# Feed-forward stage: the low parts of the weights are subtracted on GpSimd, the modulation work is loaded and summed elsewhere

**Trace summary.** The page is one execution under the profiler, slowest core; times in us unless marked ns, Lnnn a source line. Parts: engine busy times, 40 slices in busy tenths (PEclk is TensorE's granted clock), DMA queues, the critical chain, the costliest instruction groups (busy, mean ns, idle before and its releaser), DMA issues.

```text
span 2531.3 us, 33848 instructions
## 1 busy us (share of the span) xinstructions
PE 2433.8 (96%) x11563; PEld 1493.3 (59%) x11563; DVE 1436.1 (57%) x2831; ACT 872.5 (34%) x1385; POOL 1052.2 (42%) x727
## 2 busy tenths in 40 slices
PE   8999999998887988999999999999999999999999
PEld 6887777666765866544554444444444456666665
DVE  4422455356456464643595898222222289999998
ACT  3312223232212123222313555544445443333332
POOL 0001111010000002000188888888888356578886
PEclk9999799999998989999999999999999999999999
DMA  6330100255435251294244666766667799999998
GB/s 198 67 69 9 43 14 8 75 167 156 121 114 136 84 165 50 67 345 154 82 84 80 150 150 152 155 153 150 150 151 153 223 342 392 370 364 370 367 372 289
DMA packets 443845, 426.51 MB, mean 168 GB/s; under 512 B 104808, under 2 KB 359912, under 8 KB 443632
## 3 DMA queue, kind: packets, MB, share of 16 engines
q1 hardware_dynamic: 365936, 358.01, 44.4%
q0 software_dynamic: 77824, 67.41, 12.1%
HBM read 364.28 MB, written 61.05 MB: 168 GB/s over the span
## 4 chain that ended last, share of the span: by engine, by line
PE 84%; DVE 8%; DMA 3%; ACT 3%; issue 2%; SPq 1%; POOL 0%; DVEq 0%; ACTq 0%; POOLq 0%
PE psum L1476 9%; PE psum L1477 9%; PE psum L1478 9%; PE psum L1500 7%; PE psum L1501 7%; PE psum L1499 7%; PE psum L1251 6%; PE psum L896 5%; PE psum L1457 4%; DMA low<-in_w_up 3%; DVE arena L2227 3%; PE psum L1208 2%; PE psum L1210 2%; PE psum L1209 2%; PE psum L1111 1%
## 5 line engine op out<-in xcount | busy, mean ns | idle before, releaser
L793 POOL DMA_INDIRECT dense_gates<-arena x384 | 607.9, 1583 | 151.7 <-issue 116.7
L1476 PE MATMUL psum<-arena 128*128 128x512 bf16 x1024 | 389.4, 380 | 0.0
L1478 PE MATMUL psum<-arena 128*128 128x512 bf16 x1024 | 387.2, 378 | 0.0
L1477 PE MATMUL psum<-arena 128*128 128x512 bf16 x1024 | 386.6, 378 | 0.0
L2517 DVE TENSOR_TENSOR arena<-arena,psum 128x1024 bf16<-128x1024 f32 x124 | 151.5, 1221 | 352.0 <-ACT psum L1846 351.3
L1499 PE MATMUL psum<-arena,low 128*128 128x384 bf16 x1024 | 333.8, 326 | 0.0
L1501 PE MATMUL psum<-arena,low 128*128 128x384 bf16 x1024 | 333.8, 326 | 0.0
L1500 PE MATMUL psum<-arena,low 128*128 128x384 bf16 x1024 | 333.8, 326 | 0.0
L773 POOL TENSOR_TENSOR arena<-arena 128x512 f32<-128x512 f32 x25 | 31.6, 1282 | 710.3 <-ACT arena L1750 440.2
L1208 PE MATMUL psum<-split 128*128 128x512 f32 x528 | 217.5, 412 | 59.7 <-DVE split L2202 35.0
L1862 ACT ACTIVATE low<-low 128x1024 bf16<-128x1024 f32 x128 | 135.3, 1057 | 296.0 <-PE psum L1501 272.5
(11 more groups left out here) (375 smaller groups left out, 3907.2 us busy)
## 6 DMA issues: line engine op xcount, KB each, us to landing
arena<-in_uT SPq DMA_DIRECT2D x128, 512.0 KB, 4.5
low<-in_v SPq DMA_DIRECT2D x128, 512.0 KB, 5.4
gelu_spill<-cst SPq DMA_DIRECT2D x128, 256.0 KB, 3.3
arena<-in_ada_w SPq DMA_DIRECT2D x12, 2048.0 KB, 8.1
dense_gates<-arena SPq DMA_DIRECT2D x4, 6144.0 KB, 39.9
arena<-gelu_spill SPq DMA_DIRECT2D x128, 192.0 KB, 5.6
arena<-dense_gates SPq DMA_DIRECT2D x128, 192.0 KB, 6.9
low<-in_w_in SPq DMA_DIRECT2D x20, 1024.0 KB, 7.2
```

The costliest lines, as they stand in the source:

```text
L793: pool.indirect_dma_start(gate_cells, bass.IndirectOffsetOnAxis(ap=cell_of[:, n:n + 1], axis=0), gate_of[:, n:n + 1], None, compute_op=ALU ...
L1476: mm(psum[:, bank, :], hi[:, c, :], h2hi[:, c, :], start=c == 0, stop=False)
L1477: mm(psum[:, bank, :], hi[:, c, :], h2lo[:, c, :], start=False, stop=False)
L1478: last = mm(psum[:, bank, :], lo[:, c, :], h2hi[:, c, :], start=False, stop=c == DC - 1)
```

**Starting point.**

| what | value |
|---|---|
| time, median of 3 runs (lowest to highest) | 2531.97 us (2531.41 to 2532.28) |
| the profiled execution: its own time, its span | 2533.1 us, 2531.3 us |
| mean granted TensorE clock, share of full speed | 0.977 |
| busy over the span: PE, DVE, ACT, POOL | 96%, 57%, 34%, 42% |
| feed-forward matmuls in the trace: first and last start | 530.0 us, 978.2 us |
| busy in 780 to 830 us: PE, DVE, ACT, POOL | 36.37, 27.98, 11.68, 0.00 us |

**Computes.**

```python
def swiglu(x, w_gate, w_up, w_down):
    return (jax.nn.silu(x @ w_gate) * (x @ w_up)) @ w_down

# first block, D_MODEL = 1024, D_FF = 2816
    h = h + swiglu(rmsnorm(h, ffn_norm_w[l]), w_gate[l], w_up[l], w_down[l])
# second block
    c_act = jax.nn.silu(c)
    mod = c_act @ ada_w[l] + ada_b[l]          # 1024 x 6144
    shift1, scale1, gate1, shift2, scale2, gate2 = jnp.split(mod, N_MOD, axis=-1)
```

**Change tried.**

`split_low` moves from VectorE to GpSimd. The loads of the modulation tiles and their waits move from the SyncE queue to the GpSimd queue. The work of the modulation tiles becomes a generator, from which one to four operations are taken after each item. ScalarE splits the next weight ahead of its other work of an item. The rotary tables (`angles`, `table`) and the load of the positions come earlier.

```diff
+        def mod_steps(i):
+            what, q, k = ITEMS_F[i]
+            return {"g": 2, "u": 1, "down": 4 if q < 2 else 0}[what]
...
-            def load_ada(k):
-                if k >= 2:
-                    sp.wait_ge(S["mod_acc"], k - 1)
-                sp.dma_start(ada[k % 2][:, :, :], aw[:, :, k * MOD_W:(k + 1) * MOD_W]).then_inc(S[f"ada_in{k % 2}"], 16)
...
             for e in range(len(ITEMS_F) // 2):
                 what, q, k = ITEMS_F[2 * e]
-                if what == "g" and k % 2 and 3 <= k and n_ada < 11:
-                    load_ada(n_ada)
-                    n_ada += 1
...
                 load_raw(e)
...
+            def load_ada(k):
+                pool.dma_start(ada[k % 2][:, :, :], aw[:, :, k * MOD_W:(k + 1) * MOD_W]).then_inc(S[f"ada_in{k % 2}"], 16)
...
+            for k in range(2):
+                load_ada(k)
             for c in range(1, DC - 1):
                 add_square([sqf[:, i, :] for i in range(DC)], c, "sq_ready", DC + c + 1)
+
+            def split_low(i):
+                pool.wait_ge(S["fw_hi"], i + 1)
+                if i >= SPLITS:
+                    pool.wait_ge(S["ffn_ps"], i + 1 - SPLITS)
+                n = chunks_of(i)
+                pool.tensor_tensor(fwl[i % SPLITS][:, 0:n], raw[i // 2 % RAWS][:, i % 2, 0:n], fwh[i % SPLITS][:, 0:n],
+                                   ALU.subtract).then_inc(S["fw_lo"], 1)
+
+            pool.wait_ge(S["out_done"], DC)
+            n_ada, made = 2, 0
+            for i in range(len(ITEMS_F)):
+                split_low(i)
+                if i >= SPLITS + 1:
+                    made += mod_steps(i - SPLITS - 1)
+                if n_ada < MODS * P // MOD_W and made >= 10 * (n_ada - 1):
+                    pool.wait_ge(S["mod_acc"], n_ada - 1)
+                    load_ada(n_ada)
+                    n_ada += 1
...
             for i, (what, q, k) in enumerate(ITEMS_F):
+                ahead = i + SPLITS
+                if ahead < len(ITEMS_F) and not ends_part(what, q, k):
+                    split_high(ahead)
                 if what == "g":
                     act.wait_ge(S["ffn_hid"], 3 * k + 1)
                     f_(sil[:, k % 2, :], sil[:, k % 2, :], ACT.Silu).then_inc(S["ffn_sil"], 1)
...
-                if i + SPLITS < len(ITEMS_F):
-                    split_high(i + SPLITS)
+                if ends_part(what, q, k):
+                    split_high(ahead)
...
-                if i + SPLITS < len(ITEMS_F):
-                    split_low(i + SPLITS)
-                if what == "u":
...
-                    if k % 2 == 0 or k == FC - 1:
-                        mod_tile((k + 1) // 2)
+                if last:
+                    hidden_low(k, q)
+                if what == "u" and not last:
+                    hidden_low(k, q)
+                for _ in range(mod_steps(i)):
+                    next(steps, None)
+                if what == "down" and q == 1 and k == DC - 1:
+                    for _ in steps:
+                        pass
```

More of the change, by code:

```diff
@@ L574, in _ @@
                 fill(F_OUT + k, halves(F_OUT + k, wo[:, :, k * 512:(k + 1) * 512]), "g_lvE", len(ITEMS))
-            aw = io["ada_w"].rearrange("(c p) n -> p c n", p=P)
-            def load_ada(k):
-                if k >= 2:
-                    sp.wait_ge(S["mod_acc"], k - 1)
-                sp.dma_start(ada[k % 2][:, :, :], aw[:, :, k * MOD_W:(k + 1) * MOD_W]).then_inc(S[f"ada_in{k % 2}"], 16)
[L583 to L586, removed]
             wg = io["w_gate"].rearrange("(c p) n -> p c n", p=P)
@@ L603, in load_raw @@
                     sp.dma_start(raw[e % RAWS][:, j, 0:n], src).then_inc(S[f"landed{e % RAWS}"], 16)
-            n_ada = 2
             for e in range(len(ITEMS_F) // 2):
                 what, q, k = ITEMS_F[2 * e]
-                if what == "g" and k % 2 and 3 <= k and n_ada < 11:
-                    load_ada(n_ada)
-                    n_ada += 1
-                elif what == "down" and q == 2 and k == 0:
-                    load_ada(n_ada)
-                    n_ada += 1
                 load_raw(e)
-                if what == "g" and k == 10:
+                if what == "g" and k == 2:
                     sp.dma_start(posi.bitcast(I32), io["positions"].rearrange("(o t) -> o t", o=1).to_broadcast([P, SEC])).then_inc(S["table_in"], 16)
-            assert n_ada == MODS * P // MOD_W
             w2 = io["w_in2"].rearrange("(c p) n -> p c n", p=P)
@@ L773, in add_square @@
                 pool.tensor_tensor(sq[c], sq[c - 1], sq[c], ALU.add).then_inc(S["sq_sum"], 1)
+            aw = io["ada_w"].rearrange("(c p) n -> p c n", p=P)
+            def load_ada(k):
+                pool.dma_start(ada[k % 2][:, :, :], aw[:, :, k * MOD_W:(k + 1) * MOD_W]).then_inc(S[f"ada_in{k % 2}"], 16)
+            pool.wait_ge(S["x_oc"], STEPS)
+            pool.wait_ge(S["g_on"], NT)
+            for k in range(2):
+                load_ada(k)
             for c in range(1, DC - 1):
                 add_square([sqf[:, i, :] for i in range(DC)], c, "sq_ready", DC + c + 1)
+            def split_low(i):
[15 more added lines that the diff above has]
+                    n_ada += 1
             for c in range(1, DC - 1):
@@ L1709, in _, with ends_part @@
             split_high(2)
+            def ends_part(what, q, k):
+                return what == "u" and k == PARTS_F[q][1] - 1
             for i, (what, q, k) in enumerate(ITEMS_F):
+                ahead = i + SPLITS
+                if ahead < len(ITEMS_F) and not ends_part(what, q, k):
+                    split_high(ahead)
                 if what == "g":
@@ L2196, in residual @@
                 dve.tensor_tensor(xT2[:, f, :], xT2[:, f, :], psum[:, 4 + f % 2, :], ALU.add).then_inc(S["res_done"], 1)
[L2198 to L2203, removed]
             def low_part(f):
@@ L2214, in _ @@
                     low_part(f - 1)
-                if f >= DC - 2:
-                    split_low(f - (DC - 2))
             low_part(DC - 1)
@@ L2219, in _ @@
             settle(dve.reciprocal(rstd[:, 0, 0:SEC], rstd[:, 0, 0:SEC]))
[L2220 to L2240, removed]
@@ new lines, in mod_work @@
+            def mod_work():
+                for k in range(MODS * P // MOD_W):
+                    dve.wait_ge(S[f"ada_in{k % 2}"], 16 * (k // 2 + 1))
+                    settle(dve.tensor_scalar(macc, ada[k % 2][:, 0, :], cact[:, 0:1], None, ALU.mult))
+                    yield
+                    for c in range(1, DC):
+                        ins = stt(macc, ada[k % 2][:, c, :], cact[:, c:c + 1], macc, ALU.mult, ALU.add)
+                        if c < DC - 1:
+                            settle(ins)
+                            yield
+                    ins.then_inc(S["mod_acc"], 1)
+                    dve.wait_ge(S["mod_acc"], k + 1)
+                    yield
+                    settle(dve.transpose(turned, macc))
+                    yield
+                    settle(dve.tensor_reduce(modq[:, k * MOD_W // Q:(k + 1) * MOD_W // Q],
+                                             turned.rearrange("p (b i) -> p b i", i=Q), AX, ALU.add))
+                    if k == 0:
+                        settle(dve.tensor_reduce(fold[:, 0:Q], const("ident").rearrange("p (q j) -> p j q", j=Q), AX, ALU.add))
+                        settle(dve.tensor_copy(fold[:, Q:P].rearrange("p (r j) -> p r j", j=Q),
+                                               fold[:, 0:Q].unsqueeze(1).to_broadcast([P, P // Q - 1, Q])))
+                    yield
+                dve.engine_nop().then_inc(S["mod_acc"], 1)
@@ L2266, in _, with hidden_low @@
             norm = rstd[:, 0, 0:SEC]
+            steps = mod_work()
+            def hidden_low(k, q):
+                dve.wait_ge(S["ffn_sil"], DC + 2 * k + 2)
+                dve.tensor_tensor(hid_lo[:, k - PARTS_F[q][0], :], hraw[:, k % 2, :], hid_hi[:, k - PARTS_F[q][0], :],
+                                  ALU.subtract).then_inc(S["ffn_hid"], 1)
             for i, (what, q, k) in enumerate(ITEMS_F):
+                last = what == "u" and k == PARTS_F[q][1] - 1
+                dve.wait_ge(S["ffn_ps"], i + 1)
                 if what == "g":
-                    dve.wait_ge(S["ffn_ps"], i + 1)
                     dve.tensor_tensor(sil[:, k % 2, :], psum[:, k % 2, :], norm, ALU.mult).then_inc(S["ffn_hid"], 1)
                 elif what == "u":
-                    dve.wait_ge(S["ffn_ps"], i + 1)
                     dve.wait_ge(S["ffn_sil"], DC + 2 * k + 1)
@@ L2282, in _ @@
                                 "p (k r) -> p r k", r=P // Q)[:, r, :], mod_b[part, :], ALU.add))
-                if i + SPLITS < len(ITEMS_F):
-                    split_low(i + SPLITS)
-                if what == "u":
-                    dve.wait_ge(S["ffn_sil"], DC + 2 * k + 2)
-                    dve.tensor_tensor(hid_lo[:, k - PARTS_F[q][0], :], hraw[:, k % 2, :], hid_hi[:, k - PARTS_F[q][0], :],
-                                      ALU.subtract).then_inc(S["ffn_hid"], 1)
```

(10 more changed lines are left out.)

**After the run.** Faster: a run takes 3.0% less time than it did.

The changed kernel takes 2455.15 us (median of 4, 2454.4 to 2455.98) against 2532.12 us before: ratio 0.9696, 95% interval 0.968 to 0.9713. It is faster by 77 us.

The account below looks back on a forecast made before the run. TensorE was taken to bound the feed-forward stage without being kept fed: 94 us lost, less 4 and 10 us of allowances, gave 80 us less. Forecast 2454 us, 8 times in 10 between 2440 and 2484 us.

Parts of the forecast that it names:

- The loss to win back: Feed-forward stage: 94 us lost, 59.7 us of them TensorE idle, the rest in stretches at a lower granted clock.
- The allowances: Feed-forward: about 4 us for first low part behind sums of squares; 10 us for part borders, 2 MB loads, clock.
- the supposed bound: Feed-forward stage: TensorE's 1584 matmuls at full clock, 0.224 us each, take 355 us.
- The late raw weights: Feed-forward stage: raw weights stood behind a modulation wait on their queue, for which ScalarE waited 31.2 us.
- The step that failed: Feed-forward stage: the change takes 66 subtractions of 1.19 us off VectorE; GpSimd is idle there.
- dangers: Feed-forward stage: load issue holds GpSimd over 20 us, or subtraction exceeds 5.4 us; at 7 us, kernel about 2545 us.
- two counts: Feed-forward stage: 66 subtractions taken off VectorE, and eight sums of 0.75 us in a modulation tile.

Follow-up runs that it names:

- The best of the experiments: Changed kernel with the low parts' subtraction back on VectorE, loads on the GpSimd queue, tiles cut, ScalarE's new order: 2441.27 us, ratio 0.9654.

**Why the prediction was right, and where it was not.**

The prediction was 2454 us, between 2440 and 2484 us; measured were 2455.15 us.

**The main cause.** TensorE, which starts a matmul of this stage every 0.227 us, was kept waiting by VectorE's queue, and that in two ways. A whole modulation tile (a product of 0.48 us, seven sums of 0.75 us, a transpose and a reduction) stood in a ring with ScalarE, whose next high part stood behind a silu that waited for VectorE; with the loads alone moved that ring took 24.1 us for work that TensorE does in 21.8 us. And the same tile released the modulation load on the SyncE queue, behind which the raw weights were issued, 10.6 us before they landed. With both gone TensorE's idle time in the stage fell from 60.6 to 4.4 us, and its matmuls ran at a mean granted clock of 1.00 in place of 0.93 (25.1 us less of busy time). With the modulation loads alone moved the kernel took 2502.3 us, with the subtractions alone on GpSimd 2486.77 us, with all of the change but those subtractions 2441.27 us.

**The loss to win back** was put at 94 us: 449 us of stage less 355 us for 1584 matmuls of 0.224 us. That is some 8 us too much. The pace came from counting 223 matmuls in a window of 50 us, which counts those that reach over its edges. Two starts, six matmuls apart, with the subtractions back on VectorE and nothing to wait for (start us, us):

```profile
525.50 0.39 PE L1206 MATMUL psum<-split 128*128 128x512 f32 x1
...
526.86 0.39 PE L1206 MATMUL psum<-split 128*128 128x512 f32 x1
```

That is 1.36 / 6 = 0.227 us, so 359 us for the 1584, and eight matmuls of other work lie in the stage too, some 3 us by an estimate from that pace and their longer durations. The best of the experiments, with 0.7 us of idle time, has a stage of 361.9 us from first to last start, 86.3 us less than before, so hardly more was there to win.

**The allowances**, 4 us for a late start and 10 us for the rest, gave a forecast of 80 us less; the spans differ by 77.4 us. The stage started 4.0 us later and kept 366.9 - 355 = 12 us over the supposed bound. But of the 4.0 us only 2.1 us are a wait for GpSimd's first low part; the rest is within the wandering of the start between profiles (524.4 to 534.3 us). And of the 12 us, 7 us are the bound that was too low and 5.0 us what the subtractions cost on GpSimd, while the allowance was made for part borders, the issuing of loads and the clock. That the sum came so near is in part luck.

**The late raw weights**, for which ScalarE waited 31.2 us, were read rightly as a matter of the queue: moving the loads alone shortened the stage by 31.9 us. That the two numbers are so near is no proof, as waits and clock both change.

**The step that failed** is the one that counted the subtractions taken off VectorE as part of the gain, with GpSimd's idleness as proof that they cost nothing there. With everything else of the change in place, putting them back on VectorE shortens the stage by 5.0 us; with whole tiles and ScalarE's new order it does so by 8.7 us (377.4 to 368.7 us). Only in the old surroundings, with that ring in place, does moving them to GpSimd gain (44.1 us). The reason that the traces show: while GpSimd subtracts, VectorE's instructions with two inputs in SBUF stretch (750 to 1137 ns, 686 to 1457 ns), and some with one. So VectorE, rid of 81.0 us of subtractions, was busy for only 10.4 us less (1423.9 against 1434.3 us over the execution). TensorE felt it: the changed kernel's 4.4 us of idle time in the stage are one wait, which ended with a residual add at 659.45 us that stood behind such stretched work; with the subtractions on VectorE it waited 0.6 us for a residual add. The prediction came out right in time because this loss is small, TensorE being nearly fed either way. It named as dangers that VectorE's traffic slows GpSimd's subtraction beyond 5.4 us and that issuing a 2 MB load holds GpSimd for more than 20 us; neither came. GpSimd's 1024 columns took 2.13 us (at most 2.52 us), not the 2.6 us that doubling the 1.29 us for 512 columns gave, and an issue 0.89 us. VectorE paid.

**What it left out** is ScalarE's order. It never named the high part standing behind silu. That move and the cut tiles are each nearly enough alone, once the modulation loads are out of the way (stages of 368.7 and 365.5 us with the subtractions on VectorE, against 362.3 us with both). Nor did it single out the ends of the three parts, where 24.6 of the 59.7 us of idle time lay. And two counts were off: the list has 44 + 24 = 68 items, and not 66, and a tile has seven sums of 0.75 us, and not eight; the number of matmuls is not touched by that.

**What to carry to other kernels.**

Before work is moved to an idle engine, look for what stands in front of it in its queue: cutting a long chain of side work into single operations, and splitting the next weight ahead of a dependent function, took away nearly all of the wait that was left after the loads had moved, with the subtractions left where they were (a stage of 362.3 us, against 367.3 us with them on GpSimd). A load with a wait of its own does not belong in the queue that feeds the bottleneck (31.9 us of stage here). And where two engines hand work to and fro, add up one turn of that ring from the chain of waits and compare it with what the bottleneck needs for the same work.

**What the runs showed of the hardware.**

A GpSimd subtraction holds up VectorE's instructions that read two operands from SBUF. In the timeline of the changed kernel (start us, us), VectorE between 590 and 600 us:

```profile
590.61 0.69 DVE L2296 TENSOR_TENSOR low<-low,psum 128x512 f32<-128x512 f32 x1 [1.67 <-PE psum L1224]
...
592.72 1.71 DVE L2286 TENSOR_TENSOR split<-low,split 128x512 fp32r<-128x512 f32 x1 [0.70 <-ACT split L1737]
594.35 0.74 DVE L2238 SCALAR_TENSOR_TENSOR arena<-arena,low 128x512 f32<-128x512 f32 x1
596.06 0.69 DVE L2293 TENSOR_TENSOR low<-psum,arena 128x512 f32<-128x512 f32 x1 [0.97 <-PE psum L1224]
596.67 3.15 DVE L2238 SCALAR_TENSOR_TENSOR arena<-arena,low 128x512 f32<-128x512 f32 x2
```

and GpSimd in the same stretch:

```profile
591.69 2.19 POOL L778 TENSOR_TENSOR split<-low,split 128x1024 fp32r<-128x1024 f32 x1 [3.30 <-ACT split L1714]
597.13 2.14 POOL L778 TENSOR_TENSOR split<-low,split 128x1024 fp32r<-128x1024 f32 x1 [3.25 <-ACT split L1714]
```

L2286 starts inside GpSimd's subtraction, which ends at 591.69 + 2.19 = 593.88 us, and ends itself at 594.43 us, so it lasts 1.71 us and not 0.69 us. L2238, right after it and with GpSimd at rest, takes its usual 0.74 us; of the two sums from 596.67 us, one meets the next subtraction and the pair takes 3.15 us. The Trainium skill, "SBUF — State Buffer", section "Who interferes with whom", says that a VectorE instruction with two SBUF inputs and a GpSimd instruction that reads SBUF cannot hold the port pair that they share at once, that the later one waits for the other's end, and that a VectorE instruction with at most one SBUF input is spared, outside the 2-port modes, which it says that `tensor_scalar` can enter. By that rule, the trace agrees on both sides: 1457 ns in place of 686 ns with two SBUF inputs, and 688 ns with and without GpSimd's work where one input is in PSUM. The transposes (709 ns) and reductions (686 ns) with one SBUF input did not change either. "Perfetto Trace Analysis" of the Trainium skill, section "Optimizing Scalar/DVE Operations", warns that moving work between these two engines might not help, and that breaking up instructions may where the engine isn't saturated but causes bubbles elsewhere; this case measured both, 5.0 us lost by the move and 6.4 us of stage won by cutting the tiles (368.7 to 362.3 us).

Some instructions with one tensor input stretched all the same. The first product of a tile (TENSOR_SCALAR) went from 484 to 867 ns, and two of those for the rotary tables took 2.1 us instead of 0.43 us, just ahead of the residual add for which TensorE waited (timeline of the changed kernel, VectorE from 645 to 690 us):

```profile
651.75 2.11 DVE L2271 TENSOR_SCALAR arena<-arena 128x512 f32<-128x512 f32 x1
...
657.31 2.10 DVE L2277 TENSOR_SCALAR arena<-arena 128x512 f32<-128x512 f32 x1
659.45 0.69 DVE L2216 TENSOR_TENSOR low<-low,psum 128x512 f32<-128x512 f32 x1
```

and GpSimd in the same stretch:

```profile
651.53 2.05 POOL L778 TENSOR_TENSOR split<-low,split 128x1024 fp32r<-128x1024 f32 x1 [3.27 <-ACT split L1714]
...
656.97 2.16 POOL L778 TENSOR_TENSOR split<-low,split 128x1024 fp32r<-128x1024 f32 x1 [2.56 <-ACT split L1714]
```

The 2 MB loads from the GpSimd queue cost it 0.89 us each to issue, and they landed after 9.0 us (median), against 8.1 us from the SyncE queue.
